# First feed-forward pairs by eight plain products, hyena filters at full width, third token sum on GpSimd

## The diff under test

1. A new function `eight(l, f, j)` picks the pairs that are made by eight plain products of four weight quarters and the tokens' parts B11, T1 and B2: the three pairs of the first block in the first pass, and the first pair in each of the other three passes. For those pairs no sums of weights are made, and 4 weight quarters are split instead of 7. The other pairs stay as they were.
2. Both hyena filters are made in one go: the taps, sums and table products are 256 columns wide (one direction's two filters side by side) instead of 128, in half as many steps. The larger tiles go to other places in memory, and the table lies where the small tables and the masks are loaded later.
3. The sum T3 is made by GpSimd (`third_sum`); in the first pass T4, and the splits of T2, T3 and T4, come during the second and third pair (`late_sums`).
4. The first loads are reordered, and the masks and small tables are loaded after the first pass.

The core of the diff; the semaphore counts, which the rest of it moves to named events, are left out:

```diff
+PASSES = [(l, f) for l in range(LAYERS) for f in range(2)]
+
+
+def eight(l, f, j):
+
+    return j < (FF_BLOCKS[0][1] if l + f == 0 else 1)
+
+
+def units_of(l, f, j):
+    return 4 if eight(l, f, j) else UNITS
+
+
+def products_of(l, f, j):
+    return 8 if eight(l, f, j) else UNITS
...
 def filter_places():
 
-    jobs = [(0, ("mlp", 1)), (4, ("mlp", 2)), (4, None)]
-    for h, o, s in TAP_GROUPS:
-        jobs += [(1, ("taps", h, o, s, p)) for p in TAP_TILES[s][::2]] + [(3, ("sum", h, o, s))]
-        jobs += [(4 if n else 1, ("kern", h, o, a)) for n, a in enumerate(KERN_ORDER[o, s])]
+    jobs = [(2, ("mlp", 1)), (4, ("mlp", 2)), (3, None)]
+    for h, s in TAP_GROUPS:
+        jobs += [(1, ("taps", h, s, p)) for p in TAP_TILES[s][::2]] + [(3, ("sum", h, s))]
+        jobs += [(5 if n else 1, ("kern", h, a)) for n, a in enumerate(SEG_FOLDS[s])]
     out, at = {}, 0
     for gap, job in jobs:
         at += gap
-        if at % 16 > 13:
+        if at % 16 > 12:
             at = at // 16 * 16 + 16
         if job:
             out[at] = job
-    assert at < FF_OUTS and len(out) == len(jobs) - 1
+    assert at < FF_OUTS - 16 and len(out) == len(jobs) - 1
...
+        PLAIN_LEAD = (3, 3, 3, 3, 5, 5, 6, 6)
+        PLAIN_PARTS = (0, 1, 3, 5)
+        PLAIN_NAMES = ("B11", "T1", "B2", "B2")
...
-                if i == 0:
-                    load_tile(1)
-            sp.dma_start(cst[:, :], const_d).then_inc(s_const, 16)
+            load_tile(1)
             load_tile(2)
-            sp.dma_start(small[:, :], small_d[0]).then_inc(s_small, 16)
+            sp.dma_start(cst[:, 512:], const_d[:, 512:]).then_inc(s_const, 16)
...
+            def third_sum(g, i):
+                _, _, t2, a2 = pair_part(i, 2)
+                _, _, t3, a3 = pair_part(i, 4)
+                pool.wait_ge(*et.at(g, i, "T2"))
+                pool.tensor_tensor(t3[:, a3, :], t2[:, a2, :], first_tokens(g, i), ALU.subtract).then_inc(*el.inc(g, i, "T3"))
+
+            def last_sums(g):
+
+                for i in range(KH):
+                    third_sum(g, i)
...
                 elif job[0] == "taps":
-                    _, h, o, s, p0 = job
+                    _, h, s, p0 = job
                     pe.wait_ge(*fa.at(l, "sin", 2))
                     pe.wait_ge(s_hz, 64 * l + 48 + 16 * h)
+                    sums = [j for j in FILTER_JOBS[:FILTER_JOBS.index(job)] if j[0] == "sum"]
+                    if sums:
+                        pe.wait_ge(*fv.at(l, *filter_event(sums[-1])))
                     for p in (p0, p0 + 1):
                         for dr in range(2):
-                            lo = CHH * (2 * dr + o)
-                            m = mm(ps[:, p % 2, CHH * dr:CHH * dr + CHH], h1[0:64, fold_tokens(p)], hwt[0:64, lo:lo + CHH])
-                        m.then_inc(*fp.inc(l, "taps", h, o, p))
+                            c = slice(2 * CHH * dr, 2 * CHH * dr + 2 * CHH)
+                            m = mm(ps[:, p % 2, c], h1[0:64, fold_tokens(p)], hwt[0:64, c])
+                        m.then_inc(*fp.inc(l, "taps", h, p))
                 elif job[0] == "sum":
-                    _, h, o, s = job
-                    pe.wait_ge(*fg.at(l, "acc", h, o, TAP_TILES[s][-1]))
+                    _, h, s = job
+                    pe.wait_ge(*fg.at(l, "acc", h, TAP_TILES[s][-1]))
                     for dr in range(2):
-                        m = mm(bank(3, CHH), cs("ones"), acc[:, CHH * dr:CHH * dr + CHH], dr == 0, dr == 1)
-                    m.then_inc(*fp.inc(l, "sum", h, o, s))
+                        m = mm(bank(0, 2 * CHH), cs("ones"), acc[dr][:, :], dr == 0, dr == 1)
+                    m.then_inc(*fp.inc(l, "sum", h, s))
                 else:
-                    _, h, o, a = job
+                    _, h, a = job
                     s, even, odd_ = FOLDS[a]
-                    pe.wait_ge(s_tab, 16 * (len(TABLE_LOADS) * l + 4 * h + TABLE_OF[o, a] + 1))
-                    pe.wait_ge(*fv.at(l, "eo", h, o, TAP_TILES[s][-1]))
-                    for c0, tiles in ((0, even), (2 * CHH, odd_)):
+                    pe.wait_ge(s_tab, 16 * (STORES * l + KERNEL_STORES.index((h, a)) + 1))
+                    pe.wait_ge(*fv.at(l, "eo", h, TAP_TILES[s][-1]))
+                    for b, tiles in ((2, even), (3, odd_)):
                         for trig, src in enumerate((se, so)):
-                            last = (c0, trig) == (0, 0)
+                            last = (b, trig) == (2, 0)
                             for g in tiles:
                                 i = g - TAP_TILES[s][0]
-                                m = mm(ps[:, 2, c0 + CHH * trig:c0 + CHH * trig + CHH], table[:, trig, i, :], src[:, i, :],
+                                m = mm(ps[:, b, 256 * trig:256 * trig + 256], table[:, trig, i, :], src[:, i, :],
                                        g == tiles[0], g == tiles[-1] and not last)
                             if last:
-                                pe.wait_ge(*fv.at(l, "skip", h, o, s))
-                                m = mm(bank(2, CHH), cs("ones", SKIP_ROW, SKIP_ROW + 1), skip_sum[SKIP_ROW:SKIP_ROW + 1, 0:CHH],
+                                pe.wait_ge(*fv.at(l, "skip", h, s))
+                                m = mm(bank(2, 256), cs("ones", SKIP_ROW, SKIP_ROW + 1), skip_sum[SKIP_ROW:SKIP_ROW + 1, 0:256],
                                        False, True)
-                    m.then_inc(*fp.inc(l, "kern", h, o, a))
+                    m.then_inc(*fp.inc(l, "kern", h, a))
...
+            def plain_product(l, f, j, p):
+
+                i, c = p // 2, p % 4
+                pe.wait_ge(*ul.at(l, f, j, i))
+                high, low = unit_part(wh, l, f, j, i), unit_part(wl, l, f, j, i)
+                for k in range(KH):
+                    if j == 0:
+                        pe.wait_ge(*eg.at(2 * l + f, k, PLAIN_NAMES[c]))
+                    gh, gl, _, at = pair_part(k, PLAIN_PARTS[c])
+                    m = mm3_onto(bank(eight_banks(l, f, j)[p // 4 * 2 + p % 2], HALF), (high[:, k, :], low[:, k, :]),
+                                 (gh[:, at, :], gl[:, at, :]), k == 0 and c < 2, k == KH - 1, c > 1)
+                m.then_inc(*pr.inc(l, f, j, p))
+
+            def banks_left(l, f, j, *last):
+
+                pe.wait_ge(*ex.at(l, f, j, *(last or ("u1" if eight(l, f, j) else "u0",))))
+
+            def plain_pair(l, f, j):
+                if pair_before(l, f, j) and pair_before(*pair_before(l, f, j)):
+                    banks_left(*pair_before(*pair_before(l, f, j)))
+                for p in range(8):
+                    if f and p in (0, 1, 4):
+                        pe.wait_ge(s_xup, x_count(l, 2) + 13 + p // 2 + p % 2)
+                    if l + f + j and p == 5:
+                        pe.wait_ge(s_root, norms[0])
+                    if p in (2, 6):
+                        pe.wait_ge(*hd.at(l, f, j, p // 4))
+                    plain_product(l, f, j, p)
+                    if j == 0 and p == (3 if l + f else 7):
+                        norm()
+
+            def seven_pair(l, f, b, j):
+                banks_left(*pair_before(*pair_before(l, f, j)))
+                if j % 2:
+                    pe.wait_ge(s_xup, x_count(l, f) + 16 * b)
+                for i in range(UNITS):
+                    if i == 2:
+                        pe.wait_ge(*hd.at(l, f, j, 0))
+                    if i == 4:
+                        pe.wait_ge(*hd.at(l, f, j, 2))
+                    if i == 6:
+                        pe.wait_ge(*ex.at(l, f, j, "u1"))
+                    product(l, f, j, i)
...
+            def plain_exit(l, f, j, name, b):
+
+                side, t = "gu".index(name[0]), int(name[1])
+                ve.wait_ge(*pr.at(l, f, j, 4 * side + 2 + t))
+                if t:
+                    ve.wait_ge(*hd.at(l, f, j, side))
+                    step(TT(bank(b, HALF), bank(b, HALF), held[side][:, :], AD))
+                to = (silu1, gated1)[side]
+                TT(to[:, t, :], bank(b, HALF), rstd[:, t * HALF:(t + 1) * HALF], M).then_inc(*ex.inc(l, f, j, name))
+                ve.wait_ge(*ex.at(l, f, j, name))
...
+            def plain_pair(l, f, b, j, q):
+                first, banks = j == FF_BLOCKS[b][0], eight_banks(l, f, j)
+                for p in range(8):
+                    if p == 0 and not first:
+                        last_exit(l, f, j - 1)
+                    if l + f + j or p > 3:
+                        items_to(l, f, q + PLAIN_LEAD[p])
+                    if p == 0 and not first:
+                        last_lows(l, f, b, j - 1)
+                    if p == 3 and j == 0:
+                        norm()
+                    if p == 3:
+                        plain_exit(l, f, j, "g0", banks[0])
+                    if p == 4:
+                        plain_exit(l, f, j, "g1", banks[1])
+                        if l + f == 0:
+                            late_sums(j)
+                    if p == 7:
```

(174 more changed lines are left out.)

406 lines of the change are left out of this document (188 added, 218 removed).

## The computation

```python
x = x + 0.5 * swiglu(rms_norm(x, norm_ffn1), ffn1_w_in, ffn1_w_out)   # 2816 hidden channels
p = rms_norm(x, norm_mix) @ w_in
x = x + concat(rwkv7(p), neighbourhood_attention(p), hyena(p)) @ w_out
x = x + 0.5 * swiglu(rms_norm(x, norm_ffn2), ffn2_w_in, ffn2_w_out)

def swiglu(x, w_in, w_out):
    gate, up = split(x @ w_in, 2, axis=-1)
    return (silu(gate) * up) @ w_out
```

## Baseline

| | before |
|---|---|
| median of 3 runs (lowest to highest) | 3457.19 us (3455.61 to 3460.02) |
| profiled execution, its own time | 3455.17 us |
| its span in the profile | 3453.4 us |
| TensorE busy | 3263.6 us (95%) |
| VectorE busy | 2488.0 us (72%) |
| ScalarE busy | 1316.1 us (38%) |
| GpSimd busy | 74.9 us (2%) |
| chain of waits | PE 81%, DVE 13%, issue 3%, ACT 2%, DMA 1% |
| granted TensorE clock, mean | 0.984 |
| TensorE busy, 1200 to 1240 us (second pass of layer 0 begins) | 33.34 of 40 us |
| TensorE busy, 2900 to 2940 us (second pass of layer 1 begins) | 33.37 of 40 us |

### One profiled run, no edit

How to read it: one execution, slowest core, us unless ns; L and a number is a source line. 1 busy time by engine, 2 the same in 40 slices (tenths; PEclk the granted TensorE clock), 3 DMA queues, 4 the chain that set the end, 5 groups by cost and what they waited for, 6 DMA issues and landing times.

```text
span 3453.4 us, 63597 instructions
## 1 busy us (share of the span) xinstructions
PE 3263.6 (95%) x25876; PEld 3063.6 (89%) x25876; DVE 2488.0 (72%) x4660; ACT 1316.1 (38%) x2491; POOL 74.9 (2%) x112
## 2 busy tenths in 40 slices
PE   5999999999898999999989999999999978999998
PEld 5899999888776989999979999998877768999997
DVE  7777777663878677667887777776548776776666
ACT  5333334221445343333543333351234535333333
POOL 0001000000000000000000000000000000000000
PEclk8999999999999999999999999999999999999999
DMA  2222222222033112222212222232310512222222
GB/s 98 64 82 87 85 74 74 98 97 85 4 120 133 67 56 68 77 70 66 74 50 80 84 66 85 74 116 65 107 53 22 185 52 74 68 69 65 74 68 74
DMA packets 89553, 268.15 MB, mean 78 GB/s; under 512 B 10184, under 2 KB 18376, under 8 KB 87984
## 3 DMA queue, kind: packets, MB, share of 16 engines
q1 hardware_dynamic: 84368, 248.08, 22.1%
q0 software_dynamic: 4896, 16.01, 1.6%
HBM read 234.17 MB, written 29.88 MB: 76 GB/s over the span
## 4 chain that ended last, share of the span: by engine, by line
PE 81%; DVE 13%; issue 3%; ACT 2%; DMA 1%; SPq 0%; DVEq 0%; POOL 0%; ACTq 0%
PE ps L980 47%; PE ps L1064 34%; DVE uv L2809 1%; DVE wl L2288 1%; DVE gated L2334 1%; DMA wring<-wa 1%; DVE x L2196 0%; DVE rstd L2158 0%; DVE ps L2323 0%; DVE silu L2324 0%; PE ps L1528 0%; DVE gl L2427 0%; DVE gated L2329 0%; DVE wl L2149 0%; DVE act_low L2340 0%
## 5 line engine op out<-in xcount | busy, mean ns | idle before, releaser
L1064 PE MATMUL ps<-gh,wh 128*128 128x384 f32 x2464 | 833.5, 338 | 63.6 <-DVE wl L2288 25.9
L1064 PE MATMUL ps<-gl,wh 128*128 128x384 f32 x2464 | 829.6, 337 | 0.0
L1064 PE MATMUL ps<-gh,wl 128*128 128x384 f32 x2464 | 829.4, 337 | 0.0
L1064 PEld LDWEIGHTS ps<-gh,wh 128*128 128x128 f32 x2464 | 467.5, 190 | 73.0 <-DVE wl L2288 21.8
L980 PE MATMUL ps<-act_high,wh 128*128 128x384 f32 x1408 | 482.0, 342 | 11.3 <-DVE act_low L2340 11.1
L980 PE MATMUL ps<-act_high,wl 128*128 128x384 f32 x1408 | 473.0, 336 | 0.0
L980 PE MATMUL ps<-act_low,wh 128*128 128x384 f32 x1408 | 472.9, 336 | 0.0
L1064 PEld LDWEIGHTS ps<-gl,wh 128*128 128x128 f32 x2464 | 467.4, 190 | 0.4
L1064 PEld LDWEIGHTS ps<-gh,wl 128*128 128x128 f32 x2464 | 467.3, 190 | 0.0
L2196 DVE SCALAR_TENSOR_TENSOR x<-ps,x 128x384 f32<-128x384 f32 x416 | 229.2, 555 | 227.6 <-PE ps L980 227.2
L1661 ACT CAST wh<-wring 128x512 fp32r<-128x512 f32 (+2 forms) x260 | 182.9, 706 | 455.8 <-PE ps L980 368.4
(11 more groups left out here) (300 smaller groups left out, 5092.7 us busy)
## 6 DMA issues: line engine op xcount, KB each, us to landing
wring<-wa SPq DMA_DIRECT2D x244, 512.0 KB, 3.5
wring<-wa SPq DMA_DIRECT2D x128, 256.0 KB, 2.6
wring<-wa SPq DMA_DIRECT2D x64, 192.0 KB, 2.3
bias<-bias SPq DMA_DIRECT2D x24, 512.0 KB, 7.6
conv_q_k<-stage SPq DMA_DIRECT2D x28, 384.0 KB, 2.6
table<-hyc POOLq DMA_DIRECT2D x12, 512.0 KB, 4.0
kern_rows<-kst POOLq DMA_DIRECT2D x24, 256.0 KB, 3.1
outT<-x SPq DMA_DIRECT2D x2, 3072.0 KB, 9.7
```

What stands on the lines that cost most here:

```text
L1064: m = pe.matmul(out, lhs[a], rhs[b], start=start and n == 0, stop=stop and n == 2, skip_group_check=onto)
```

## On the chip

The edit hardly moved the run time (+0.23%).

| | before | after |
|---|---|---|
| median, in one comparison (lowest to highest) | 3458.13 us (3454.75 to 3462.72, 9 runs) | 3465.88 us (3464.3 to 3469.96, 9 runs) |
| after over before, 95% interval | | 1.0023 (1.0014 to 1.0031) |
| span of the profiled execution | 3453.4 us | 3464.1 us |
| TensorE busy | 3263.6 us | 3266.8 us |
| VectorE busy | 2488.0 us | 2444.6 us |

The change made the kernel 7.7 us slower. TensorE's busy time hardly moved, so the extra products and the cheaper filters nearly cancel in it; the time came from idle TensorE.

The account below looks back on a forecast made before the run. TensorE was taken to bound the whole kernel, busy 3263.6 of 3453.4 us. Eighth products +24, pass starts -31 and filters -28 summed to -35 us, so 3422 us, range 3400 to 3446.

Parts of the forecast that it names:

- The third sum on GpSimd is off the path: At the starts of feed-forward passes: T3, made on GpSimd, delays nothing, as it is first read one pair later; no size.
- Filters, 28 us less: Filter products: half as many matmuls, twice as wide; tables 53.8 to 41, taps 30.0 to 22, shorter waits; about 28 us less.
- Eighth products +24 us: Feed-forward passes: six pairs get an eighth product of 12 matmuls, 4.06 us each; 24 us added.
- starts -31 us: Starts of feed-forward passes: of 42 us TensorE idle, 26 us come back, plus some 5 us of clock.
- The named other side: Starts stay bound by norm and VectorE, wider filter steps make TensorE wait; about 3470 us; chance of slower 0.08.

## Review

### Why the prediction was wrong

The prediction was 3422 us, faster by 35 us; the kernel took 3465.88 us, slower by 7.7 us.

**The main cause stands in none of its terms: a wait that became late.** The wider table of the filters took the place of the small tables, so these are now loaded after the first pass of each layer, behind the 3 MB store of x. TensorE waits for them right there, ahead of the projections, though it reads them only some 118 us later (732.9 against 614.9 us). The trace shows two waits of 11.1 us, and a granted clock of 0.74 in the 20 us around the first. With that wait moved to the first reader, and nothing else, the kernel took 3439.2 us, 26.7 us less; the kernel before with the late load alone took 3483.84 us, 24.7 us more. The change was described with this part in it, as a reordering of loads, and the prediction gave it no term. What it missed is where the wait for the moved load stands, and that line wasn't in the diff.

**"The third sum on GpSimd is off the path": this step failed.** The sum itself is read late, as the prediction said, but GpSimd slows VectorE while it makes it, and at the first start TensorE waits for VectorE. With the sum put back on VectorE, and the wait moved, the kernel took 3431.78 us, 7.4 us less than with the wait moved alone; some 5 us of that stand at the starts of the passes. Four second sums of VectorE took 3.71 us beside GpSimd and 2.20 us without it, and TensorE's waits for the low parts there, 1.9 us, went away. The Trainium skill, page "SBUF — State Buffer", section "Who interferes with whom", says that a VectorE instruction with two SBUF inputs contends with a GpSimd instruction that reads SBUF, and that the order of issue decides which of the two is blocked. This trace agrees: a low part issued 40 ns before GpSimd's sum kept its 0.56 us, the next one, issued 0.44 us after it, took 1.76 us in place of 1.01.

**Filters, 28 us less: right in kind, mis-sized.** They won 12 to 16 us: the two stretches that hold them, from the first output tile to the end of each layer's first pass, are 12.1 us shorter in the changed kernel with the later wait and 15.7 us shorter with the full-width filters and seven products everywhere. (That kernel took 3444.26 us against 3459.3; the starts of its three later passes, with the token sums in the change's new order, T1 and B2 first, took 8.9 us more.) A 256-column float32 matmul costs 0.265 to 0.280 us busy in the table products, not 0.257 as in the row that was taken as its price; the taps need 25.7 us, not 22; and the waits around them, which the prediction shortened, mostly stayed: 8.9 us before taps and sums in the changed kernel, 10.0 before.

**Eighth products +24 us, starts -31 us: the balance was about right once GpSimd is out of the way, though not in its parts.** The prediction added 4.06 us for each of six eighth products and took 31 us off for idle time and clock at the starts. The product's price held: 72 more matmuls of some 337 ns are 24 us. In the kernel with the later wait and the third sum on VectorE the first output tile of the first pass came 8.4 us sooner, though three more products lie ahead of it; over the starts of the three later passes together about nothing was won (0.4 us lost). A balance of -7 us had been forecast; -8.0 us came, all from the first start. As the change was made, with GpSimd's sums, the first start won 6.4 us and the later ones lost about 3.

The steps in order, each a measured kernel: 3459 us before; 3444.3 with the wide filters and the new order of the sums; 3437.9 with eight products in the first three pairs; 3431.8 with eight in the later first pairs; 3439.2 with the third sum on GpSimd; 3465.9 with the early wait, as the change was made. (The first five were measured in two comparisons, whose kernels before agree within 0.2 us, though on two chips; the last in a third, whose kernel before was 1 us faster.)

**The named other side.** The prediction's way to a slower kernel, starts bound by the norm and VectorE with the wider filter steps waiting for GpSimd's additions, gave 3470 us. The time is near, the reason isn't: TensorE's waits for the magnitudes that GpSimd adds went only from 1.3 to 2.7 us in all.

### What to carry to other kernels

When a load is moved, look for every wait on it, also outside the diff: TensorE stopped at the wait, 118 us ahead of the first use, and a wait that cost nothing while the load came early became a stop of 11.1 us once the load sat behind a large store. Before work is given to an idle engine, ask what it shares with the busy one: here 16 sums of 0.55 us were moved off VectorE, and the kernel became 7.4 us slower. When a change has several parts, the rows of each give its price, and one kernel for each part shows which row was mistaken, if it changes that part alone: the kernel for the filters also had the new order of the sums, and what the two did could be told apart only stretch by stretch.

### What the runs showed of the hardware

- A load of 256 KB, issued 0.39 us after a store of 3 MB on the same queue, landed 10.1 us after its issue; the store itself took 9.7 us. Weight tiles of 512 KB take a median of 3.5 us.
- GpSimd took 5.17 us for four subtractions of 128x384 float32 and 1.38 us for one; VectorE takes 0.55 us.
- Twice the columns make a float32 matmul of the tables 1.6 times as long in busy time (0.176 to 0.280 us for one group, 0.160 to 0.265 for the other), so half as many save 17 to 21%, not half.
- After the idle 11 us the first matmuls of the projection ran at the lower of the two clock levels, 1.2 GHz: from 615 to 618 us the granted clock was 0.50, from 619 to 640 us 1.00. Without the stop it was 1.00 from 600 to 620 us.
- The same program up to the end of layer 0's first pass, with GpSimd's sums, took 2.0 us more or less from its first output tile to there: -4.6 us against the kernel before in one trace, -6.6 in another. The granted clock from 80 to 140 us was 0.89 in the first and 0.94 in the second.

Left open: what makes the clock differ there between the two; and what the wide filters would give with the old order of the sums at the later starts.
